# First branch of two hybrid layers: attention chains of ScalarE and VectorE placed ahead of, and between, the two parts of the weight splits

**Profile.** One profiled execution on the slowest core, in us unless ns is written; L12 is line 12 of the kernel. 1 busy time (PEld: TensorE's weight loads), 2 busy tenths in 40 slices (PEclk: granted clock), 3 DMA queues, 4 the chain that ended last, 5 costly groups with the idle time before them and its releaser, 6 DMA issues. The chain is left out here.

```text
span 3362.4 us, 72952 instructions
## 1 busy us (share of the span) xinstructions
PE 3319.8 (99%) x27834; PEld 3279.7 (98%) x27834; DVE 2190.8 (65%) x3584; ACT 1714.9 (51%) x2803; POOL 309.7 (9%) x314
## 2 busy tenths in 40 slices
PE   7999999999999999999999999999999999999999
PEld 7999999999999999899999999999899999999999
DVE  7667666656656666678755665665778755666655
ACT  5555644434434455656544554444665654554443
POOL 1010100000000025011002200001012101210000
PEclk9999999999999999999999999999999999999999
DMA  5334455555555554344455545554444455445554
GB/s 187 109 112 148 176 185 190 188 187 186 190 186 188 186 189 163 135 163 163 156 203 184 180 163 188 187 198 177 148 151 164 155 178 206 173 163 188 188 206 163
DMA packets 90629, 584.28 MB, mean 174 GB/s; under 512 B 10480, under 2 KB 11120, under 8 KB 28400
## 3 DMA queue, kind: packets, MB, share of 16 engines
q1 hardware_dynamic: 88992, 577.47, 48.6%
q0 software_dynamic: 1488, 4.72, 0.4%
HBM read 580.05 MB, written 2.10 MB: 173 GB/s over the span
## 5 line engine op out<-in xcount | busy, mean ns | idle before, releaser
L174 DVE TENSOR_TENSOR w_lo<-raw,w_hi 128x768 fp32r<-128x768 f32 (+5 forms) x1202 | 1378.7, 1159 | 372.3 <-ACT w_hi L163 365.0
L193 PE MATMUL bank<-h,w_hi 128*128 128x256 f32 x5168 | 1459.2, 282 | 17.2 <-DVE w_lo L174 12.7
L163 ACT ACTIVATE w_hi<-raw 128x768 fp32r<-128x768 f32 (+4 forms) x1190 | 1096.8, 969 | 689.8 <-PE bank L195 614.6
L195 PE MATMUL bank<-h,w_lo 128*128 128x256 f32 x5168 | 1443.7, 279 | 0.0
L194 PE MATMUL bank<-h,w_hi 128*128 128x256 f32 x5168 | 1443.4, 279 | 0.0
L193 PEld LDWEIGHTS bank<-h,w_hi 128*128 128x128 f32 x5168 | 972.7, 188 | 22.8 <-DVE w_lo L174 10.8
L194 PEld LDWEIGHTS bank<-h,w_hi 128*128 128x128 f32 x5168 | 972.9, 188 | 2.6 <-issue 1.9
L195 PEld LDWEIGHTS bank<-h,w_lo 128*128 128x128 f32 x5168 | 972.5, 188 | 0.0
L193 PE MATMUL bank<-mixed,w_hi 128*128 128x256 f32 x2272 | 634.8, 279 | 0.7 <-DVE w_lo L174 0.7
L194 PE MATMUL bank<-mixed,w_hi 128*128 128x256 f32 x2272 | 634.1, 279 | 0.0
L195 PE MATMUL bank<-mixed,w_lo 128*128 128x256 f32 x2272 | 634.0, 279 | 0.0
(11 more groups left out here) (408 smaller groups left out, 3335.7 us busy)
## 6 DMA issues: line engine op xcount, KB each, us to landing
raw<-in_w SPq DMA_DIRECT2D x485, 1024.0 KB, 4.8
raw<-in_w_br SPq DMA_DIRECT2D x96, 512.0 KB, 3.9
raw<-in_w_uq SPq DMA_DIRECT2D x8, 768.0 KB, 4.4
raw<-in_w_ukv SPq DMA_DIRECT2D x8, 512.0 KB, 3.2
bias_t<-in_bias POOLq DMA_DIRECT2D x16, 192.0 KB, 4.2
x<-in_x SPq DMA_DIRECT2D x4, 512.0 KB, 8.3
raw<-in_w_kr SPq DMA_DIRECT2D x4, 512.0 KB, 3.3
out_x<-x SPq DMA_DIRECT2D x3, 512.0 KB, 7.5
```

The costliest lines, as they stand in the source:

```text
L163: act.activation(w_hi[:, b % 2, c], raw[:, b, c], ACT.Copy).then_inc(S["hi_done"], 1)
L174: dve.tensor_tensor(w_lo[:, b % 2, c], raw[:, b, c], w_hi[:, b % 2, c].bitcast(F32), ALU.subtract).then_inc(S["lo_done"], 1)
L193: pe.matmul(o, w_hi[:, b % 2, c], a_hi, start=start and k == t0, stop=False)
L195: last = pe.matmul(o, w_lo[:, b % 2, c], a_hi, start=False, stop=stop and k == t0 + nt - 1)
```

**Old kernel.**

| | before |
| --- | --- |
| median of 3 runs | 3364.19 us (3363.44 to 3365.39) |
| profiled execution, its own time | 3364.12 us |
| its span | 3362.4 us |
| TensorE matmul busy | 3319.8 us (99%) |
| VectorE busy | 2190.8 us (65%) |
| ScalarE busy | 1714.9 us (51%) |
| mean granted TensorE clock | 0.998 |

**Reference program.**

```python
def _hybrid_layer(x, ...):
    u = rmsnorm(x, g_pre) @ w_in            # a_cq, a_ckv, a_kr, a_z, ... are columns of u
    qa  = (rmsnorm(a_cq, a_g_cq) @ a_w_uq)   # 8 heads x (128 + 64)
    kva = (rmsnorm(a_ckv, a_g_ckv) @ a_w_ukv)  # 8 heads x (128 + 128)
    qn = rmsnorm(qa[..., :128], ...);  qr = rope(rmsnorm(qa[..., 128:], ...))
    kn = rmsnorm(kva[..., :128], ...); kr = rope(rmsnorm(a_kr, ...))
    p  = softmax(mask(qn @ kn.T + qr @ kr.T))
    o_a = (p @ kva[..., 128:]) * silu(a_z)
    ...                                      # two more attention branches, gates, w_out
```

**Modification.** In the first branch each split of ScalarE and VectorE is cut into its two parts, and hooks are called at three places: ahead of the split ("front"), between its parts ("mid") and behind it, as before. On ScalarE `norm` of T moves to mid of unit 0; the exponentials of T, the copy of the values and `norm` of T + 1 go, in this order, ahead of the split at unit 1; the exponentials of T + 1 and the copy of p of T go ahead of the split at unit 2, the copy of p of T + 1 ahead of that at unit 3. On VectorE `norm` of T and the rotation's sums move to mid of unit 0, the maxima go ahead of the splits at units 1 and 2, the divisions (and `norm` of T + 1) between their parts. The evictions of the z units and their exponentials go from behind one split to ahead of the next one. Head bodies get the same places; TensorE's program is not touched.

```diff
--- before.py
+++ after.py
@@ -1529,8 +1529,8 @@
 
 def hybrid_layers(nc, t, out, ctx, S, g):
     sb, at_least, first_tiles = g["sb"], g["at_least"], g["first_tiles"]
-    load_unit, split_hi, split_lo, split_lo_part, unit, unit_tiles, of = (
-        g[k] for k in ("load_unit", "split_hi", "split_lo", "split_lo_part", "unit", "unit_tiles", "of"))
+    load_unit, split_hi, split_hi_part, split_lo, split_lo_part, unit, unit_tiles, of = (
+        g[k] for k in ("load_unit", "split_hi", "split_hi_part", "split_lo", "split_lo_part", "unit", "unit_tiles", "of"))
     x, h, ident, ones, ones64, eps, shared = (g[k] for k in ("x", "h", "ident", "ones", "ones64", "eps", "shared"))
     bank, m, sqx, tn, rn, mid = (g[k] for k in ("bank", "m", "sqx", "tn", "rn", "mixed"))
     w_hi, w_lo, first_tiles = (g[k] for k in ("w_hi", "w_lo", "first_tiles"))
@@ -1904,23 +1904,24 @@
             def pair_hooks(l, j, k):
 
                 T, pair = head_no(l, BR_A, 2 * j), l * (NH // 2) + j
-                if k == 0:
+                if k == ("mid", 0):
                     norm(BR_A, T)
+                elif k == 0:
                     for b in range(2):
                         act.wait_ge(S[f"bank{b}"], 2 * (base(l) - N_FIRST) + 2 * (L_A + j) + 2)
                     squares(T + 1, 0, pre[:, 1, :], sq)
                     squares(T + 1, 1, pre[:, 4, :], sq)
-                elif k == 1:
-                    norm(BR_A, T + 1)
+                elif k == ("front", 1):
+                    exponentials(BR_A, T, None)
                     act.wait_ge(S["unit_done"], 4 * (base(l) + L_A + j) + 4)
                     act.wait_ge(S["o_mm"], T)
                     act.activation(v_tok[:, :, :].rearrange("p e (t s) -> p e t s", t=2),
                                    m[4][:, :].rearrange("p (t e s) -> p e t s", t=2, e=2), ACT.Copy).then_inc(S["v_tok"], 1)
-                    exponentials(BR_A, T, None)
-                elif k == 2:
+                    norm(BR_A, T + 1)
+                elif k == ("front", 2):
+                    exponentials(BR_A, T + 1, None)
                     p_copy(T)
-                    exponentials(BR_A, T + 1, None)
-                else:
+                elif k == ("front", 3):
                     p_copy(T + 1)
 
             def pair_tail(l, j, k):
@@ -1956,7 +1957,13 @@
                 n, pair = base(l) + L_A + i, l * (NH // 2) + i
                 T = head_no(l, BR_A, 2 * i)
                 for b in range(4):
-                    split_hi(act, n + (b + 1) // 4, (b + 1) % 4, {1: UQ, 2: HALF}.get(b, UNIT))
+                    cols = {1: UQ, 2: HALF}.get(b, UNIT)
+                    hooks(("front", b))
+                    if b in (1, 2):
+                        z_take(n, b - 1, b - 1)
+                    split_hi_part(act, n + (b + 1) // 4, (b + 1) % 4, 0, cols)
+                    hooks(("mid", b))
+                    split_hi_part(act, n + (b + 1) // 4, (b + 1) % 4, 1, cols)
                     hooks(b)
                     if b == 3:
                         act.wait_ge(S["qr_ss"], pair + 1)
@@ -1964,7 +1971,6 @@
                         act.wait_ge(S["qr_ln"], pair + 1)
                         act.activation(ors, ors, ACT.Exp, scale=-0.5).then_inc(S["qr_rs"], 1)
                     if b < 2:
-                        z_take(n, b, b)
                         continue
                     act.wait_ge(S["unit_done"], 4 * n + b + 1)
                     if b == 2:
@@ -1992,7 +1998,10 @@
                 i = 2 * two + e
                 n, T = base(l) + (L_B, L_C)[br - 1] + i, head_no(l, br, i)
                 for b in range(4):
-                    split_hi(act, n + (b + 1) // 4, (b + 1) % 4)
+                    hooks(("front", b))
+                    split_hi_part(act, n + (b + 1) // 4, (b + 1) % 4, 0)
+                    hooks(("mid", b))
+                    split_hi_part(act, n + (b + 1) // 4, (b + 1) % 4, 1)
                     hooks(b)
                     if b == 1 and e == 1:
                         values(l, br, two, n, T)
@@ -2223,17 +2232,19 @@
 
             def pair_hooks(l, j, k):
                 T, pair = head_no(l, BR_A, 2 * j), l * (NH // 2) + j
-                if k == 0:
+                if k == ("mid", 0):
                     norm(l, BR_A, T, None, 0)
                     pair_rope(pair)
-                elif k == 1:
+                elif k == ("front", 1):
+                    maxima(BR_A, T, None)
+                elif k == ("mid", 1):
+                    divide(BR_A, T, None)
                     norm(l, BR_A, T + 1, None, 1)
-                    maxima(BR_A, T, None)
-                    divide(BR_A, T, None)
-                elif k == 2:
+                elif k == ("front", 2):
                     maxima(BR_A, T + 1, None)
+                elif k == ("mid", 2):
                     divide(BR_A, T + 1, None)
-                else:
+                elif k == 3:
                     gate_out(BR_A, T, None, 0)
 
             def pair_tail(l, j, k):
@@ -2254,13 +2265,11 @@
                         z_one(T, 1)
                     if br == BR_B:
                         rotate(T, B)
-                elif k == 1:
-                    return
                 elif k == 2:
                     maxima(br, T, B)
                     if br == BR_B:
                         divide(br, T, B)
-                elif br == BR_C:
+                elif k == 3 and br == BR_C:
                     divide(br, T, B)
 
             def head_tail(l, br, two, e, k):
@@ -2276,8 +2285,15 @@
             def pair_body(l, i, hooks):
                 n, pair = base(l) + L_A + i, l * (NH // 2) + i
                 for b in range(4):
+                    hooks(("front", b))
+                    if b in (1, 2):
+                        at_least(dve, "z_silu", head_no(l, BR_A, 2 * i))
+                        evict(dve, n, b - 1, pre[:, 7 + b - 1, :])
                     if b < 3:
-                        split_lo(dve, n, b + 1, {1: UQ, 2: HALF}.get(b, UNIT))
+                        cols = {1: UQ, 2: HALF}.get(b, UNIT)
+                        split_lo_part(dve, n, b + 1, 0, cols)
+                        hooks(("mid", b))
+                        split_lo_part(dve, n, b + 1, 1, cols)
                         hooks(b)
                     else:
                         split_lo_part(dve, n + 1, 0, 0)
@@ -2290,15 +2306,15 @@
                         dve.wait_ge(S["qr_pre"], pair + 1)
                         dve.scalar_tensor_tensor(rope[:, 0, :], pre[:, 2, :], gq[:, 1:2], ors, ALU.mult, ALU.mult).then_inc(S["qr_n"], 1)
                         pair_turn(pair)
-                    if b < 2:
-                        at_least(dve, "z_silu", head_no(l, BR_A, 2 * i))
-                        evict(dve, n, b, pre[:, 7 + b, :])
 
             def head_body(l, br, two, e, hooks):
                 i = 2 * two + e
                 n, T = base(l) + (L_B, L_C)[br - 1] + i, head_no(l, br, i)
                 for b in range(4):
-                    split_lo(dve, n + (b + 1) // 4, (b + 1) % 4)
+                    hooks(("front", b))
+                    split_lo_part(dve, n + (b + 1) // 4, (b + 1) % 4, 0)
+                    hooks(("mid", b))
+                    split_lo_part(dve, n + (b + 1) // 4, (b + 1) % 4, 1)
                     hooks(b)
                     if b < 2:
 
```

**Estimate beforehand.** TensorE, busy 99% of the span, was taken as the bound. Eight chains losing about 0.8 us each give +6.4 us, and a little more at the transposes: 3371 us, range 3360 to 3377.

**Effect.** About level: a run takes 0.20% more time than it did.

| | before | after |
| --- | --- | --- |
| median of 14 runs each | 3365.17 us (3363.44 to 3367.11) | 3371.35 us (3370.27 to 3373.78) |
| ratio after / before, 95% interval | | 1.0020 (1.0012 to 1.0027) |
| span of the profiled execution | 3362.4 us | 3370.0 us |
| TensorE matmul busy | 3319.8 us | 3321.9 us |
| mean granted TensorE clock | 0.998 | 0.998 |

The changed kernel is 0.2% slower, about 6.2 us. The predicted time was 3371 us.

What follows compares the result with a forecast made beforehand.

Steps and rivals of the forecast that it cites:

- The cause that it named: Score of T + 1: a new wait of 1.5 us, as its norm stands behind other ScalarE and VectorE work.
- The length of the path: From the end of the score of T to that of T + 1: about 6.95 us, against 5.45 before.
- The price of a chain: Each of eight chains: new wait of 1.5 us against 0.72 won, a loss of about 0.8 us.
- the gain: Score of T: its 0.72 us wait for the rotated queries goes, as these come about 2 us earlier.
- The end of the body stays: End of a body: short waits stay, since ScalarE has the same work before the squares TensorE's next norm needs.
- a further small loss at the transposes of T + 1: Transposes of T + 1: a little more loss where the division now comes just after they want it.
- The other side: Norm of T + 1 ready in time, rotation's and copies' waits (1.2 us a chain) gone: 3355 us; faster 0.17.

**Why the prediction was right.**

Predicted were 3371 us, from a loss of 0.8 us in each of eight chains; measured were 3371.35 us, against 3365.17 us before. A chain is the attention work of one pair of heads, T and T + 1; the score of a head is TensorE's product of its normed queries and keys. The stated range, 3360 to 3377 us, also holds the time of the kernel before and would have been hit without any effect; what tells is whether the terms of the sum hold.

- **The cause that it named is the cause.** It said that the score of T + 1, which found its normed queries ready before, would now wait for them, since `norm` of T + 1 had gone behind the exponentials and the values' copy on ScalarE and behind a part of the split and the division on VectorE. In the changed kernel TensorE's list of waits has 11.0 us for these queries, eight times, 1.3 to 1.5 us each; before there was no such wait. With ScalarE's `norm` alone put ahead of the exponentials the kernel took 3362.86 us; with VectorE's products alone put ahead of the split, ScalarE's program being left as changed, it took 3359.34 us, against 3371.35. The first cut in the serial path leaves 0.2 to 0.4 us of the wait in each chain, the second none. In the second ScalarE's splits and the first part of VectorE's start as late as in the changed kernel, and the list of TensorE's waits has none for a split in either, so it is the path and not a lack of weights.
- **The length of the path.** It was added up as 6.95 us from the end of the score of T to the score of T + 1, from single records and hand-overs. In the changed kernel it ran from 1394.45 to 1401.37, 6.92 us, and TensorE had come after 5.45 us before: 1.47 us of wait, where the prediction had 1.5. The sum of durations in program order over three engines was good to 0.1 us.
- **The price of a chain.** The prediction set a new wait of 1.5 us against a won 0.72, 0.8 us net, 6.4 us for eight. Measured, the distance from score to score grew by 1.37 to 1.57 us (mean 1.45), and 0.56 us was won on the mean; 0.89 net, 7.1 us for eight. The medians differ by 6.2 us, with an interval of some 4 to 9, so they do not tell 6.4 from 7.1.
- **The term that was mis-sized: the gain.** The prediction took one body's wait of 0.72 us for the rotated queries as the gain of each chain. The distance that it stands in fell by 0.68, 0.88 and 0.67 us in three chains and not at all in the first, which had no such wait.
- **The end of the body stays.** The prediction held that copying p earlier would not shorten a body's end, because ScalarE has the same work before the squares that TensorE's next sums need. The copies came earlier and TensorE's waits for them, 1.2 us in the layer, went; yet the distance from the score of T + 1 to the next pair's sums stayed at 11.6 to 11.8 us. The rows bear the reason out. First the kernel before, then the changed one; ScalarE's first record behind the queries' unit, its squares, and TensorE's sums:

```profile
1404.16 0.39 ACT L1972 ACTIVATE pre<-m 128x256 f32<-128x256 f32 x1 [1.09 <-PE m L195]
1409.33 0.37 ACT L1862 ACTIVATE sqx<-bank 128x256 f32<-128x256 f32 x1
1409.75 1.13 PE L2465 MATMUL m<-sqx,shared 128*128 128x512 f32 x2 [0.15 <-ACT sqx L1862]
```

```profile
1407.62 0.38 ACT L1978 ACTIVATE pre<-m 128x256 f32<-128x256 f32 x1 [0.73 <-PE m L195]
1412.78 0.37 ACT L1862 ACTIVATE sqx<-bank 128x256 f32<-128x256 f32 x1
1413.20 1.12 PE L2481 MATMUL m<-sqx,shared 128*128 128x512 f32 x2
```

In both kernels ScalarE works from the first of these records to the squares without a break, and the sums start 0.05 us after the squares end, 5.59 and 5.58 us after ScalarE began on this unit. The copy of p that now stands earlier in that list is still in it.
- **Half borne out:** a further small loss at the transposes of T + 1, because their division comes late. They do come later: in the first three chains they start 0.35 to 0.39 us after the matmul ahead of them, against 0.11 to 0.15 before, and in the body shown they start at 1407.56, 0.05 us after the division ends. The list of waits names none of it. But it is no loss, since the next sums are set by ScalarE's squares.
- **The other side.** The prediction named 3355 us, if the path overlapped better and all waits went. The kernel with VectorE's products moved ahead came nearest, 3359.34 us, 0.15% under the kernel before. The rest of the change is thus worth something: with `norm` and the rotation alone moved between the split's parts the kernel took 3364.63 us, as before, because the transposes then waited for divisions that came no earlier. In the kernel with VectorE's products moved ahead, which brings the exponentials and divisions earlier too, the won time stays; which other part of the change has a share in that, no run separates.

Matmul busy time does not show any of this: it rose by 2.1 us while the span grew by 7.6, and its share is 99% in both kernels. The Trainium skill, page "Perfetto Trace Analysis", section "Identifying the Most-Contended Engine", says that matmul busy time is no good measure of how close a kernel is to its roofline, because pipelined instructions look smaller in the trace; the two shares of 99% agree in so far as they do not tell the kernels apart. The waits by name and, better, the distances between fixed records of TensorE did show it.

**What to carry to other kernels.**

When work is moved forward in an engine's program, price what it steps in front of: an operation whose input arrives late (here the exponentials, which wait for maxima) is dear ahead of one that is ready and that the bounding engine will want soon. Here it was enough to break the path at one place, and the break on VectorE, right before the result, did more than the one on ScalarE (112.42 against 113.62 us a layer, 115.16 before the change). Add up the new path from record to record over all engines and compare it with the time until the bounding engine comes for the result; a wait won is kept only if the next consumer's inputs come earlier too. Multiply by what each repetition shows, not by the one that was looked at.

**What was not expected of the hardware.**

Nothing in single operations. The changed kernel and the two that reorder one thing in it run the same program up to the first layer's first sums of a norm, yet in the profiled executions these begin at 1328.35 us (ScalarE's norm first), 1330.37 (as changed) and 1331.21 (VectorE's norm ahead). This spread of 2.9 us is nearly half of the effect, so spans of single executions could not have told the kernels apart to a microsecond, while the distances inside the branch mostly repeated within a tenth of a us from chain to chain.
